# A decoder trunk on eight cores: a fourteenth slot for weight units, the attention bias in three buffers filled by one transfer each, and three weight products ahead of the attention's transposes

### Which function is being tuned?

```python
for i in range(DEPTH):
    h = rmsnorm(x, norm_mix[i])
    if i % N_MIXERS == 0:
        mix = sliding_window_attention(h, ...)   # s = q k^T/8 + bias, masked; softmax with sink; w_o
    else:
        mix = multiscale_pool_mixer(h, ...)
    x = x + mix
    h = rmsnorm(x, norm_ffn[i])
    x = x + conv_gated_mlp(h, ...)  # (silu(gate) * val) @ w_down, D_FF = 5632

# inside sliding_window_attention
bias = rel_bias[:, _t5_band_buckets()]           # one value per head and distance
s = jnp.where(mask, s + bias, NEG_INF)
m = jnp.maximum(jnp.max(s, axis=-1, keepdims=True), sink)
p = jnp.exp(s - m)
p = p / (jnp.sum(p, axis=-1, keepdims=True) + jnp.exp(sink - m))
```

### What was edited?

The weight stream gets 14 slots instead of 13; the room comes from a smaller `scaled_x`, from the pool's maps (loaded later, into shared memory) and from the bias rows. The first scaled inputs lie in the fourteenth slot until it is first loaded. The bias table is laid out by groups of four heads, so that a position's four heads are neighbours: the DRAM rows hold 4 x 296 values per group, the middle part is stored in rows of 2 KB and the masked ends in two transfers of their own, and a group of four heads is read back in one transfer of 84 rows of 3,392 B, 8 transfers instead of 32. The mask is added to the first 148 keys of 212 only. VectorE reads the bias with a stride of four values. In an attention block TensorE multiplies three units before the transposes, and ScalarE and VectorE copy, split and scale in another order. Unit 278, the third from the end, is split by quarters. The diff leaves out the hunk that only declares two semaphores, and context.

```diff
@@ -31,7 +31,7 @@
-LO_SLOTS, HI_SLOTS = 13, 4
+LO_SLOTS, HI_SLOTS = 14, 4
@@ -118,20 +118,21 @@
     LAST_WHOLE = UNITS - HG
-    BY_CHUNK = [UNITS - HG - 1, UNITS - 1]
+    BY_CHUNK = [UNITS - HG - 2, UNITS - HG - 1, UNITS - 1]
     WHOLE_UNITS.add(LAST_WHOLE)
...
-    X_SLOTS = [LO_SLOTS - 2, LO_SLOTS - 1]
+    X_SLOTS = [LO_SLOTS - 3, LO_SLOTS - 2]
...
-    BIAS_AFTER = {8 + i: (i // 4, i % 4, 1) for i in range(12)}
-    BIAS_AFTER |= {u: (s, first, 2) for u, s, first in ((20, 3, 0), (21, 3, 2), (22, 4, 0), (23, 4, 2), (26, 5, 0), (27, 5, 2), (28, 6, 0), (29, 6, 2), (31, 7, 0), (32, 7, 2))}
+    BIAS_AFTER = {7: 0, 8: 1, 9: 2, 22: 3, 23: 4, 26: 5, 27: 6, 32: 7}
+    GROUP = UNIT_K
+
@@ -154,7 +155,7 @@
-    bias_rows_dram = nc.dram_tensor("bias_rows_dram", [NH, BIAS_ROW], F32)
+    bias_rows_dram = nc.dram_tensor("bias_rows_dram", [2 * NKV, BIAS_ROW, GROUP], F32)
@@ -174,15 +175,15 @@
     assert KC * KEYS <= len(X_SLOTS) * UNIT_K * UNIT_N
+    first_scaled = nc.alloc_sbuf_tensor_at("first_scaled", [P, 2, UNIT_K, KEYS], F32, offset=raw_at + (LO_SLOTS - 1) * UNIT_K * UNIT_N * 4)
     w_hi = place("w_hi", [P, HI_SLOTS, UNIT_K, UNIT_N], F32R)
...
     h_whole = place("h_whole", [P, UNIT_K, WIN])
-    scaled_x = place("scaled_x", [P, 2, UNIT_K, KEYS])
+    scaled_x = place("scaled_x", [P, 2, UNIT_K, WIN])
     cols = place("cols", [P, 5 * KC + 2])
...
     stack = place("stack", [P, BAND])
-    pool_maps = place("pool_maps", [P, DG, T_MLP[1]])
     flags = place("flags", [P, 4])
@@ -197,13 +198,17 @@
+    pool_maps = place("pool_maps", [P, DG, T_MLP[1]])
+    place_at[0] = shared_at
...
+    bias_rows = nc.alloc_sbuf_tensor_at("bias_rows", [P, WINDOW, GROUP], F32, offset=place_at[0])
...
+    assert WINDOW * GROUP <= 2 * 4 * WIN
@@ -215,19 +220,21 @@
-    place_at[0] += 1792
...
-    bias = [place(f"bias{i}", [P, 4, KEYS]) for i in range(BIAS_SLOTS)]
+    bias = [place(f"bias{i}", [P, KEYS, GROUP]) for i in range(BIAS_SLOTS)]
...
-    assert place_at[0] <= sq_end
-    place_at[0] = sq_end
-    bias_rows = place("bias_rows", [P, BIAS_ROW])
+    place_at[0] = max(place_at[0], sq_end)
...
+    k_t_at = place_at[0]
+    bias_fill = place("bias_fill", [P, WIN * GROUP])
+    onehot_back = place("onehot_back", [P, WINDOW])
+    assert WIN * GROUP + WINDOW <= NKV * KEYS
+    place_at[0] = k_t_at
@@ -333,6 +342,8 @@
                     sp.wait_ge(h_whole_ready, 1)
+                if u == LO_SLOTS - 1:
+                    sp.wait_ge(h_ready, len(H_FIRST))
                 if u >= DG + ON_THE_WAY:
@@ -344,16 +355,15 @@
-            def load_bias(s, first, count):
-
-                if first == 0 and s < BIAS_SLOTS:
-                    sp.wait_ge(bias_stored, 16)
-                    sp.wait_ge(x_folded, s + 1)
-                elif first == 0:
-                    sp.wait_ge(biased, s - BIAS_SLOTS + 1)
-                for j in range(first, first + count):
-                    src = bass.AP(tensor=bias_rows_dram, offset=(4 * s + j) * BIAS_ROW + 1, ap=[[1, WIN], [1, KEYS]])
-                    sp.dma_start(bias[s % BIAS_SLOTS][0:WIN, j, :], src).then_inc(bias_landed[s % BIAS_SLOTS], 16)
+            def load_bias(g):
+
+                if g < BIAS_SLOTS:
+                    sp.wait_ge(bias_stored, 48)
+                    sp.wait_ge(x_folded, g + 1)
+                else:
+                    sp.wait_ge(biased, g - BIAS_SLOTS + 1)
+                src = bass.AP(tensor=bias_rows_dram, offset=(g * BIAS_ROW + 1) * GROUP, ap=[[GROUP, WIN], [1, KEYS * GROUP]])
+                sp.dma_start(bias[g % BIAS_SLOTS][0:WIN].rearrange("p k h -> p (k h)"), src).then_inc(bias_landed[g % BIAS_SLOTS], 16)
@@ -374,7 +384,7 @@
                 if u in BIAS_AFTER:
-                    load_bias(*BIAS_AFTER[u])
+                    load_bias(BIAS_AFTER[u])
             for n in range(HG):
@@ -387,6 +397,11 @@
             pool.dma_start(ident[:], ident_in).then_inc(ident_landed, 16)
+            pool.wait_ge(bias_filled, 1)
+            for first in (0, KEYS):
+                pool.dma_start(bias_rows_dram.ap()[:, first:first + WIN, :].rearrange("g r h -> g (r h)"), bias_fill[0:2 * NKV, :]).then_inc(bias_stored, 16)
+            pool.wait_ge(table_landed, 32)
+            nc.gpsimd.tensor_copy(onehot_back[0:NB, :], onehot[0:NB, ::-1]).then_inc(onehot_turned, 1)
@@ -399,18 +414,19 @@
             pool.wait_ge(bias_built, 1)
-            pool.dma_start(bias_rows_dram.ap()[:, :], bias_rows[0:NH, :]).then_inc(bias_stored, 16)
+            pool.dma_start(bias_rows_dram.ap()[:, WIN:KEYS, :].rearrange("g r h -> g (r h)"),
+                           bias_rows[0:2 * NKV].rearrange("g r h -> g (r h)")).then_inc(bias_stored, 16)
             pool.dma_start(key_mask[0:WIN, :], key_mask_in).then_inc(consts_landed, 16)
...
             pool.dma_start(stack[:], stack_in).then_inc(taps_landed, 16)
-            pool.dma_start(pool_maps[0:T_POOL], pool_maps_in).then_inc(taps_landed, 16)
-
-            def mask_bias(s):
-
-                pool.wait_ge(bias_landed[s % BIAS_SLOTS], 64 * (s // BIAS_SLOTS + 1))
-                rows = bias[s % BIAS_SLOTS][0:WIN]
-                nc.gpsimd.tensor_tensor(rows, rows, key_mask[0:WIN, ::-1].unsqueeze(1).broadcast_to([WIN, 4, KEYS]), ALU.add).then_inc(bias_ready, 1)
+
+            def mask_bias(g):
+
+                pool.wait_ge(bias_landed[g % BIAS_SLOTS], 16 * (g // BIAS_SLOTS + 1))
+                rows = bias[g % BIAS_SLOTS][0:WIN, BAND:KEYS, :]
+                nc.gpsimd.tensor_tensor(rows, rows, key_mask[0:WIN, KEYS - BAND - 1::-1].unsqueeze(2).broadcast_to([WIN, KEYS - BAND, GROUP]),
+                                        ALU.add).then_inc(bias_ready, 1)
@@ -423,10 +439,12 @@
                         mask_bias(1)
+                        mask_bias(2)
                     else:
                         pool.wait_ge(probs_ready, 2 * old + 2)
-                        for half in range(2):
-                            mask_bias(2 * new + half)
+                        if old:
+                            mask_bias(2 * new)
+                        mask_bias(2 * new + 1)
             pool.wait_ge(o_lo, 2 * NKV)
@@ -447,6 +465,9 @@
                            rstd_steps(stage) - POOL_RSQRT_STEPS + 1)
+                if stage == S_WO:
+                    pool.wait_ge(units_done, U_MLP0)
+                    pool.dma_start(pool_maps[0:T_POOL], pool_maps_in).then_inc(maps_landed, 16)
                 if stage == S_POOL:
@@ -482,8 +503,8 @@
                 act.wait_ge(scaled, n + 1)
-                nc.scalar.copy(h_old[:, 4 * n:4 * n + 4, 0:OLD], scaled_x[:, FIRST_SLOT[n], :, 0:OLD])
-                nc.scalar.copy(h_win[:, 4 * n:4 * n + 4, 0:WIN], scaled_x[:, FIRST_SLOT[n], :, OLD:KEYS]).then_inc(h_hi_ready, 1)
+                nc.scalar.copy(h_old[:, 4 * n:4 * n + 4, 0:OLD], first_scaled[:, FIRST_SLOT[n], :, 0:OLD])
+                nc.scalar.copy(h_win[:, 4 * n:4 * n + 4, 0:WIN], first_scaled[:, FIRST_SLOT[n], :, OLD:KEYS]).then_inc(h_hi_ready, 1)
@@ -540,32 +561,31 @@
                     nc.scalar.activation(q_rows[0:WIN], ps[0:WIN, Q_BANKS[new % 2], :], ACT.Square, scale=token_rstd[0:WIN, 1:2]).then_inc(q_squared, 1)
-                if old:
-                    copy_o_hi(old - 1, 1)
                 split_hi(u + 2 if old is None else u + 3)
...
                     act.wait_ge(k_turned, 1)
+                    act.wait_ge(bias_stored, 48)
                     nc.scalar.activation(k_t[:, :, 0:OLD], ps[:, 2, :].rearrange("p (h q) -> p h q", h=NKV), ACT.Identity, scale=k_gain)
...
                     exps(1)
+                split_hi(u + 5 if u + 3 in WHOLE_UNITS else u + 4)
+                if old is not None:
                     copy_pt(0)
-                if u + 3 not in WHOLE_UNITS:
-                    split_hi(u + 4)
-                split_hi(u + 5)
-                if old is not None:
                     copy_pt(1)
-                    copy_o_hi(old, 0)
                 if new is not None:
...
                     nc.scalar.activation(q_t[:], ps[:, Q_BANKS[new % 2], 0:4 * WIN].rearrange("p (c q) -> p c q", c=4), ACT.Identity, scale=q_gain).then_inc(q_t_ready, 1)
+                if old is not None:
+                    copy_o_hi(old, 0)
+                    copy_o_hi(old, 1)
+                if u + 3 not in WHOLE_UNITS:
+                    split_hi(u + 5)
                 split_hi(u + 6)
-                if new is None:
-                    copy_o_hi(old, 1)
@@ -589,7 +609,7 @@
                 if c == 0:
-                    act.wait_ge(taps_landed, 16 * 3)
+                    act.wait_ge(taps_landed, 16 * 2)
                 act.wait_ge(u_turned, c + 1)
@@ -701,16 +721,16 @@
                     dve.wait_ge(h_ready, H_FIRST.index(1) + 1)
-                nc.vector.tensor_tensor(scaled_x[:, FIRST_SLOT[n]], x_all[:, chunks, :], by_token, ALU.mult).then_inc(scaled, 1)
+                nc.vector.tensor_tensor(first_scaled[:, FIRST_SLOT[n]], x_all[:, chunks, :], by_token, ALU.mult).then_inc(scaled, 1)
...
```

(46 more changed lines are left out.)

### Where does the old version spend its time?

The page is one execution under the profiler, slowest core; times in us unless marked ns, Lnnn a source line. Parts: engine busy times, 40 slices in busy tenths (PEclk is TensorE's granted clock), DMA queues, the critical chain, the costliest instruction groups (busy, mean ns, idle before and its releaser), DMA issues.

```text
span 916.7 us, 10028 instructions; the slowest of 8 cores (908.3 to 916.7 us)
## 1 busy us (share of the span) xinstructions
PE 879.7 (96%) x3654; PEld 519.8 (57%) x3654; DVE 687.3 (75%) x831; ACT 589.4 (64%) x668; POOL 100.0 (11%) x155
## 2 busy tenths in 40 slices
PE   8988989999999999999999999799999999999997
PEld 5644556655556656656656665555555555555545
DVE  2957989767777777777877797458778787777766
ACT  3656667756676666666666767257667667666664
POOL 3333440420000000000000004430000000000000
PEclk9999989999999999999999999799999999999999
DMA  8999999999999999999999999999999999999994
GB/s 262 315 307 320 315 332 298 333 340 344 332 331 344 344 331 335 344 339 329 340 345 340 335 339 336 345 340 332 336 334 330 344 346 342 335 342 342 340 340 172
DMA packets 45633, 301.37 MB, mean 329 GB/s; under 512 B 5451, under 2 KB 8439, under 8 KB 9616
## 3 DMA queue, kind: packets, MB, share of 16 engines
q1 hardware_dynamic: 45184, 300.04, 97.4%
q0 software_dynamic: 400, 0.69, 0.4%
HBM read 300.41 MB, written 0.30 MB: 328 GB/s over the span
## 4 chain that ended last, share of the span: by engine, by line
DMA 49%; PE 43%; DVE 2%; ACT 2%; POOL 1%; SPq 1%; issue 1%; ACTq 0%
DMA raw<-in_w_units 42%; PE ps L953 11%; PE ps L954 11%; PE ps L955 11%; PE ps L943 8%; DMA raw<-in_w_last 6%; DMA bias<-bias_rows_dram 1%; DVE w_lo L678 1%; ACT w_hi L472 1%; PE ps L1135 1%; PE ps L1186 1%; SPq L344 1%; POOL token_rstd L314 0%; PE ps L966 0%; DVE scaled_x L691 0%
## 5 line engine op out<-in xcount | busy, mean ns | idle before, releaser
L678 DVE TENSOR_TENSOR w_lo<-raw,w_hi 128x2048 fp32r<-128x2048 f32 x228 | 523.0, 2307 | 89.4 <-ACT w_hi L472 86.7
L472 ACT CAST w_hi<-raw 128x2048 fp32r<-128x2048 f32 x228 | 431.9, 1904 | 94.4 <-DMA raw<-in_w_units 48.8
L953 PE MATMUL ps<-w_hi,h_win 128*84 128x512 f32 (+2 forms) x596 | 250.0, 419 | 2.5 <-DVE w_lo L678 2.3
L954 PE MATMUL ps<-w_lo,h_win 128*84 128x512 f32 (+2 forms) x596 | 236.6, 397 | 0.0
L955 PE MATMUL ps<-w_hi,h_win 128*84 128x512 f32 (+2 forms) x596 | 236.0, 396 | 0.0
L943 PE MATMUL ps<-raw,h_whole 128*84 128x512 f32 (+2 forms) x400 | 179.9, 592 | 0.0
L953 PEld LDWEIGHTS ps<-w_hi,h_win 128*84 128x84 f32 (+2 forms) x596 | 87.3, 147 | 58.6 <-issue 8.6
L954 PEld LDWEIGHTS ps<-w_lo,h_win 128*84 128x84 f32 (+2 forms) x596 | 87.1, 146 | 52.9 <-issue 9.0
L955 PEld LDWEIGHTS ps<-w_hi,h_win 128*84 128x84 f32 (+2 forms) x596 | 86.9, 146 | 52.3 <-issue 1.4
L943 PEld LDWEIGHTS ps<-raw,h_whole 128*84 128x84 f32 (+2 forms) x400 | 57.9, 146 | 92.5 <-issue 85.0
L953 PE MATMUL ps<-w_hi,g_hl 128*82 128x512 f32 x176 | 72.7, 413 | 0.3 <-DVE w_lo L678 0.3
(11 more groups left out here) (153 smaller groups left out, 645.4 us busy)
## 6 DMA issues: line engine op xcount, KB each, us to landing
raw<-in_w_units SPq DMA_DIRECT2D x260, 1024.0 KB, 9.3
raw<-in_w_last SPq DMA_DIRECT2D x21, 1024.0 KB, 9.3
bias<-bias_rows_dram SPq DMA_DIRECT2D x32, 69.6 KB
x_all<-in_x SPq DMA_DIRECT2D x4, 424.0 KB, 12.7
raw<-in_w_last SPq DMA_DIRECT2D x4, 256.0 KB, 6.1
taps<-in_taps POOLq DMA_DIRECT2D x1, 352.0 KB, 8.9
out<-x_half SPq DMA_DIRECT2D x2, 128.0 KB, 1.7
pool_maps<-in_pool_maps POOLq DMA_DIRECT2D x1, 84.6 KB, 7.5
```

The costliest lines, as they stand in the source:

```text
L472: nc.scalar.copy(w_hi[:, s % HI_SLOTS], raw[u % LO_SLOTS][:]).then_inc(hi_split, 1)
L678: nc.vector.tensor_tensor(w_lo[u % LO_SLOTS][:], raw[u % LO_SLOTS][:], w_hi[:, s % HI_SLOTS].bitcast(F32), ALU.subtract).then_inc(lo_split, 1)
L953: nc.tensor.matmul(o, hi, w_hi[:, hi_at, k, :], start=(first and k == 0), stop=False)
L954: nc.tensor.matmul(o, hi, w_lo[lo_at][:, k, :], start=False, stop=False)
```

### What were the times without the change?

| | |
|---|---|
| time, median of 3 runs | 919.34 us (916.92 to 921.77) |
| the profiled execution: time, span | 918.46 us, 916.7 us |
| spans of the cores | 908.3 to 916.7 us |
| TensorE busy | 879.7 us (96%) |
| VectorE busy, ScalarE busy | 687.3 us (75%), 589.4 us (64%) |
| DMA | 301.37 MB, mean 329 GB/s |
| chain that ended last | DMA 49%, TensorE 43% |

### What did the forecast say?

The weight stream was taken to bound the kernel, with the bias also on the path. Bias rows 7.7 us plus slot 2.25 us made 10 us at best, less 2 us, giving 911.5 us, range 905.5 to 917.5 us.

### What happened to the run time?

The edit cost 0.57% of the run time.

The kernel after takes 928.44 us (median of 20 executions, 914.58 to 1004.1) beside 920.52 us before (20 executions, 916.92 to 1021.34). The ratio is 1.0057, with a 95% interval of 1.0035 to 1.0078: slower by about half a per cent, where 911.5 us was forecast.

The account below looks back on a forecast made before the run.

Parts of the forecast that it names:

- The DMA engines are busy all the time: Weight stream bounds the kernel: DMA busy from 25 us on, except 150 to 175 us, at a share of 0.91.
- The bias rows, four times as long: Roughly 90 us with bias rows mixed in: moving at the rate of units, 343 GB/s, saves about 7.7 us.
- The slot: One more unit of lead, 3.06 us; gives back at most 2.25 us of the starved stretch from 150 to 175 us.
- TensorE moves forward with fewer waits: Attention blocks: TensorE, idle 4.2 and 5.1 us in 25 us, advances with the transfers; a third unit covers part of the wait.
- The sum for a core at full clock: Whole kernel: 7.7 + 2.25 = 10 us at best, less an estimated 2 us for what does not pass through the attention blocks.
- The way to the slower side: Attention blocks: new joints cause two 3 us waits, eating the transfers' gain, 921 us; slower by over 0.5% had chance 0.06.

### Why was the prediction wrong?

The main cause of the measured 1.0057 is the granted clock of TensorE on pairs of neighbouring cores, which the prediction did not have at all. In the profiled execution cores 4 and 5 were granted 0.81 of the clock from 88 to about 249 us and took 921.5 and 922.1 us, while the other six took 905.5 to 913.9 us. At that clock TensorE was slower than the stream of weights: from 88 to 250 us core 5 received 310 GB/s and core 3, at full clock but for short dips, 329. That is 3.1 MB less, an estimate of 9.0 us at 343 GB/s, and their spans differ by 9.9 us. Over all 20 executions the cores that fell to a mean clock of 0.94 to 0.97 took 923.8 us on average and those at full clock 910.4 us. The metric is the slowest core, so one such pair is enough. 19 of the 20 executions had one or more, and the same 19 took over 922 us; of the kernel before, whose clocks were not kept there, 7 of 20 did. In executions without a fallen pair the change does make the kernel faster: repeated beside the kernel before on one chip, it took 911.18 us against 914.37 us.

The Trainium skill, "TensorE: Matmul & The Clock Gate", section "Seeing it yourself", describes a current limiter that sets a whole die to 13/16 of the clock, 0.8125, under dense matmuls on several cores. The level agrees with the 0.81 seen here; the extent does not, since core 6 of the same die had 1.00 from 150 us on while 4 and 5 were down.

What brings the fall is not settled. Tied to the change it is only by the first measurement; in the repetition the unchanged kernel after had 5 fallen pairs of 32 and the kernel before 10 of 60. An idle gap of 4.7 us given back to TensorE at 60 us did not prevent it (6 pairs of 20), one of 6.8 us at 80 us neither (7 of 40), and with the old order in the attention blocks it came in 4 executions of 4. Closing the 2.3 us gap in the kernel before did not bring it (4 pairs of 40, beside 14 of 76 of the unmodified kernel). So no single gap is the trigger and the new joints aren't needed for it. Whether denser work over the first 100 to 200 us brings it, on some chips or at some times only, wasn't isolated; which chip the first measurement used is not known, and the kernel after was not repeated there.

Point by point, what was forecast:

- "The DMA engines are busy all the time" and the queue bounds the kernel: right for cores at full clock, which had a DMA share of 0.99 to 1.00 from 132 to 250 us. On the fallen cores it turned over: TensorE bounds, the DMA share drops to 0.81 from 175 to 200 us, and the queue waits 82.2 us for TensorE's split products on core 5, where the six cores at full clock have 3.6 to 23.0 us.
- The bias rows, four times as long, were to go at the rate of units and save 7.7 us. This term is the one that was mis-sized, by most of its amount. From 24 to 132 us the mean rate rose from 315 to 320 GB/s; (320 - 315) / 320 of 108 us is an estimate of 1.7 us, and about half of that is the queue's fuller share (0.99 to 1.00). While three of the transfers landed, at a full share, the rate was 272 GB/s on core 0. With rows from an ordinary, aligned source it was 271 GB/s; with 128 rows instead of 84 it was 265 GB/s and the whole kernel took 922.7 us. The prediction read the low rate of before as the cost of short packets; it belongs to the bias rows at 3,392 B as well. The term took the rate of one kind of transfer for another that no row had shown.
- The slot was to end the starved stretch from 150 to 175 us, worth at most 2.25 us. Core 7, from which this was read, was the worst of the eight: they had 300 to 336 GB/s there, a mean of 322. After, the mean is 337 GB/s, an estimate of 1.1 us. With 13 slots it is 328 GB/s and the gain 2.5 us instead of 3.2 us, on another chip. So the slot does part of it, 0.9 us by these rates, and the cap on the term held.
- TensorE moves forward with fewer waits: right as to the fact, from a mean of 433 matmuls started between 24 and 132 us to 469 on cores at full clock. With the old order in the attention blocks it was 439, so most of this lead is the new joints', but it brings little time: 907.9 us with the old joints and 907.5 us with the new, as the mean span of the cores at full clock.
- The sum for a core at full clock was 8 us; the runs show 3.2 us. Of the 17 us between the 928.44 us measured and the 911.5 us forecast, about 5 us are these terms and the larger rest is the clock.
- The way to the slower side was named as joints that hold TensorE up, 921 us. That this lies nearer to the measured time than the forecast is luck, and the mechanism was wrong: TensorE was held by its clock and not by waits.

The change also has a cost that the prediction put at nothing. VectorE now reads the bias with a stride of four values, and its fused addition and maximum over 84x212 takes 600 ns instead of 430 ns, on all eight cores (medians of 32). That is 5.4 us of VectorE's time over the attention blocks; what it costs the kernel was not isolated.

### What carries over to other kernels?

A kernel timed by its slowest core is timed by the unluckiest one: look at span and clock of every core in many executions before a change is judged, and give a fallen clock a chance of its own in the forecast of any kernel that keeps TensorE busy on all cores. A low rate at a full DMA share says that something in the mix is dear, not what; price the new form of a transfer from a row in which that form moves, here a 12 us stretch, before its saving is booked. Read a stall on all cores and not on the slowest alone: here one core had 300 GB/s where the mean was 322. And repeat an unchanged kernel beside its variants on one chip: here the first variant with a gap given back, read alone by its profile and its ratio of 0.9967, would have seemed to show a trigger that isn't one.

### What did the runs show of the hardware that was not expected?

- A granted clock of 0.81, neither 1.2 nor 2.4 GHz, taken by a pair of neighbouring cores together for 161 us (88 to 249 us) while core 6 of the same die had 1.00 from 150 us on. Both pairs of a die, and pairs of both dies, fall in other executions.
- Bias transfers of rows of 3,392 B hold the mixed stream at 261 to 277 GB/s from 36 to 48 us, at a full DMA share, on the eight cores of the profiled execution, where the unit stream alone runs at about 340. With a plain source instead of the skewed one it is 264 to 281 GB/s.
- Moving one idle stretch of TensorE made another: with the 2.3 us gap at 60 us closed, the gap at 78 us grew from 3.45 to 7.28 us on the same core and the time stayed (ratio 0.9996).
- VectorE's fused addition and maximum over 84x212 in float32 took 430 ns with the bias contiguous and 600 ns with every fourth value read.
